# Hybrid attention and MLP layer: turning the normalised MLP input by transposing transfers instead of identity products

## The diff under test

The scaled tile is turned by a transposing transfer from `vn` to `vT` on the sync queue. The identity products and ScalarE's copies of them are gone. The transfer is recorded right behind the tile's `v_scale`, and the first up-projection block is no longer cut into pieces.

```diff
--- before.py
+++ after.py
@@ -1207,17 +1207,13 @@
                 square_sum(i, j)
                 if j == 0 and i >= 2:
                     v_scale(i - 2)
+                    v_tile(i - 2)
 
         def v_scale(i):
             E('dve', 'scalar_tensor_tensor', out=vn[i % 3], in0=h[:, i, :], scalar=hst[3][:, i, 0:1], in1=gmlp, op0=ALU.mult, op1=ALU.mult)
 
         def v_tile(i):
-            vb = vn[i % 3]
-            bi = nbank()
-            ptb = banks[bi][:, :].bitcast(BF16)
-            for c in range(8):
-                E('pe', 'transpose', inc=c == 7, out=ptb[:, c * 128:(c + 1) * 128], in_=vb[:, c * 128:(c + 1) * 128], identity=identb[:, :])
-            E('act', 'copy', out=vT[:, :, i * 128:(i + 1) * 128], in_=ptb.rearrange('p (c t) -> p c t', c=8))
+            P.dma('sp', vT[:, :, i * 128:(i + 1) * 128], vn[i % 3], transpose=True)
 
         def up(fb, tg, cs=(0, 1, 2, 3)):
             su = slot('UP%d' % fb, 8)
@@ -1254,21 +1250,15 @@
             out_tile(i)
             if i == 0:
                 P.dma('sp', gmlp, gmlp_d)
-            if i >= 3:
-                v_tile(i - 3)
         P.dma('sp', gfin, gfin_d)
         done('OUT0')
         done('OUT1')
         inv_rms(15)
-        v_scale(14)
-        up(0, 0, (0, 1))
-        v_tile(13)
-        v_scale(15)
-        up(0, 0, (2, 3))
-        v_tile(14)
-        up(0, 1, (0, 1))
-        v_tile(15)
-        up(0, 1, (2, 3))
+        for i in (14, 15):
+            v_scale(i)
+            v_tile(i)
+        up(0, 0)
+        up(0, 1)
         up(0, 2)
         up(0, 3)
         done('UP0')
```

## The program it belongs to

```python
# x: (8, 2048, 1024) float32; D_FF = 4096
h = h + y @ w_out                               # y: gated merge of the two mixers
v = rms_norm(h, norm_mlp)
h = h + jnp.square(jax.nn.relu(v @ w_up)) @ w_down
return rms_norm(h, norm_final)
```

## Where the time went without the edit

| | us |
|---|---|
| median of 3 runs | 1181.09 |
| lowest and highest | 1180.12 to 1181.48 |
| the profiled execution's own time | 1180.81 |
| its span, slowest core (core 5) | 1179.2 |
| spans of all cores | 1175.8 to 1179.2 |
| busy TensorE, VectorE, ScalarE | 1126.7, 653.2, 623.1 |

### Profiler output for the unedited kernel

One profiled execution on the slowest core, in us unless ns is written; L12 is line 12 of the kernel. 1 busy time (PEld: TensorE's weight loads), 2 busy tenths in 40 slices (PEclk: granted clock), 3 DMA queues, 4 the chain that ended last, 5 costly groups with the idle time before them and its releaser, 6 DMA issues.

```text
span 1179.2 us, 25453 instructions; the slowest of 8 cores (1175.8 to 1179.2 us)
## 1 busy us (share of the span) xinstructions
PE 1126.7 (96%) x8735; PEld 610.7 (52%) x8735; DVE 653.2 (55%) x1482; ACT 623.1 (53%) x1264; POOL 73.0 (6%) x136
## 2 busy tenths in 40 slices
PE   3888989999999999999999999999999999999997
PEld 2455655676575757644444455444444444444443
DVE  2555767655545455544344466356556564747377
ACT  4755888999999999932222366321111212030354
POOL 1000222122110000000000000000000000000000
PEclk9999999999999999999999999999999999999999
DMA  9963000002020034182032222312212111222034
GB/s 201 200 149 62 5 10 9 8 6 44 9 37 6 3 54 83 30 268 36 11 62 36 53 38 46 80 37 36 37 36 37 36 36 36 36 36 37 1 123 164
DMA packets 19228, 65.86 MB, mean 56 GB/s; under 512 B 4416, under 2 KB 5184, under 8 KB 15136
## 3 DMA queue, kind: packets, MB, share of 16 engines
q0 software_dynamic: 5184, 34.15, 16.8%
q1 hardware_dynamic: 13920, 30.08, 8.1%
HBM read 89.38 MB, written 8.39 MB: 83 GB/s over the span
## 4 chain that ended last, share of the span: by engine, by line
PE 89%; DMA 4%; DVE 3%; issue 2%; ACT 1%; DVEq 0%; POOL 0%; ACTq 0%; POOLq 0%; SPq 0%
PE bank L328 89%; DMA RG<-x 4%; DVE RG L328 2%; ACT RG L328 1%; POOL RG L328 0%; DVEq L167 0%; DVE arena L328 0%; DVEq L160 0%; DVE uT L328 0%; ACTq L167 0%; POOLq L167 0%; SPq L167 0%
## 5 line engine op out<-in xcount | busy, mean ns | idle before, releaser
L328 ACT ACTIVATE RG<-bank 128x512 bf16<-128x512 f32 (+3 forms) x888 | 452.0, 618 | 336.4 <-PE bank L328 331.5
L328 PE MATMUL bank<-uT,arena 128*128 128x512 bf16 x2048 | 490.3, 379 | 1.3 <-DVE arena L328 0.9
L328 PE MATMUL bank<-RG 128*128 128x65 bf16 (+8 forms) x3780 | 323.7, 225 | 14.0 <-DVE RG L328 11.2
L328 PEld LDWEIGHTS bank<-uT,arena 128*128 128x128 bf16 x2048 | 199.4, 98 | 213.4 <-issue 1.7
L328 DVE TENSOR_TENSOR RG<-RG,bank 128x512 f32<-128x512 f32 x320 | 218.9, 687 | 144.7 <-PE bank L328 141.5
L328 PE MATMUL bank<-arena,RG 128*128 128x512 bf16 x1280 | 279.5, 379 | 0.0
L328 PEld LDWEIGHTS bank<-RG 128*128 128x128 bf16 (+3 forms) x3780 | 198.7, 97 | 106.8 <-issue 21.9
L328 DVE TENSOR_TENSOR RG<-RG 128x512 bf16<-128x512 f32 (+3 forms) x199 | 118.3, 595 | 154.5 <-ACT RG L328 150.5
L328 PEld LDWEIGHTS bank<-arena,RG 128*128 128x128 bf16 x1280 | 124.8, 98 | 148.1
L328 ACT ACTIVATE RG<-RG 128x512 f32<-128x512 f32 (+3 forms) x149 | 86.8, 586 | 75.6 <-DVE RG L328 46.4
L328 ACT ACTIVATE RG<-bank,prm_s 128x512 f32<-128x512 f32 x64 | 43.9, 687 | 117.5 <-PE bank L328 114.8
(11 more groups left out here) (40 smaller groups left out, 296.8 us busy)
## 6 DMA issues: line engine op xcount, KB each, us to landing
arena<-wall POOLq DMA_DIRECT2D x30, 1024.0 KB, 9.8
RG<-x SPq DMA_DIRECT2D x32, 512.0 KB, 16.6
out<-RG SPq DMA_DIRECT2D x32, 256.0 KB, 2.1
RG<-c_qx SPq DMA_DIRECT2D x8, 144.0 KB
arena<-wall POOLq DMA_DIRECT2D x4, 256.0 KB, 16.1
RG<-wall POOLq DMA_DIRECT2D x1, 1024.0 KB, 13.9
arena<-wall POOLq DMA_DIRECT2D x1, 576.0 KB, 10.8
RG<-c_kx SPq DMA_DIRECT2D x4, 144.0 KB
```

The source lines that it names most:

```text
L328: return P.emit(eng, lambda e, method=method, kw=kw: getattr(e, method)(**kw), ins, outs, inc)
```

## Expected

TensorE, without gaps in the output projection, was taken to set the pace; removing its identity products gave a floor of 1181.1 - 7.2 = 1173.9 us. The forecast was 1174.5 us, range 1173 to 1222.

## Measured

New time over old: 0.9937, so faster.

| | before | after |
|---|---|---|
| median of 6 runs, us | 1181.21 | 1173.69 |
| ratio, 95% interval | | 0.9937 [0.9926, 0.9949] |
| the profiled execution's own time, us | 1180.81 | 1172.47 |
| its span, slowest core (core 5 in both), us | 1179.2 | 1171.0 |

The kernel became 7.5 us faster, 0.6%.

The account below looks back on a forecast made before the run.

Parts of the forecast that it names:

- The main term: Output projection: eight identity products take 0.45 us of TensorE's chain per tile; removing sixteen turns saves 16 x 0.45 = 7.2 us.
- ScalarE's copies: Output projection: ScalarE loses a 0.99 us copy per tile, off the path, since ScalarE and VectorE keep up with TensorE.
- The transfers stay hidden: Sync queue, sixteen 256 KB transfers: 4.1 us allowed each before TensorE waits, 3 us estimated for a turned tile.
- The slow alternative: Sync queue: 1,024 pieces of 0.11 us make 7 us per transfer; TensorE waits 47 us, about 1221 us; slower given 0.42.
- the ring of three scaled tiles: Scaled tiles' buffers before the transfers: allows the same 4.1 us pace, with eight banks between VectorE and TensorE.
- budget of 4.1 us: First scaled tile to the last tile's first reader in the up-projection: (743 - 678) / 16 = 4.1 us per transfer.
- the fast and the slow case: Sync-queue transfers: hidden, or late enough that TensorE waits, about 1221 us; chances 0.52 faster, 0.06 the same, 0.42 slower.

## Afterwards

### Why the prediction was right

**The main term.** It said that TensorE sets the pace where the tiles are turned, that eight identity products take 0.45 us of its stream, and that sixteen turns are worth 16 x 0.45 = 7.2 us. The stage became 7.15 us shorter (117.65 to 110.50 us on the slowest core), and the kernel 7.5 us (1181.21 to 1173.69 us). That the products' own time on TensorE is the cause is shown: with the identity products put back as dead work beside the transfers the kernel took 1180.66 us, ratio 1.000, and the stage 117.66 us; with dead ScalarE copies put back instead, and the first up-projection block cut in pieces as before, it took 1173.65 us and the stage 110.62 us.

**The length of the record is not the cost.** The prediction took the distance between two starts and not the recorded length. A row of eight identity products shows 0.61 us and each one 219 ns, which would make 9.8 us or 28 us of sixteen turns. What counts in a stream without gaps is the distance to the next start, 0.45 us, and that was what came back.

**ScalarE's copies.** It took their 0.99 us per tile as off the path. With dead copies put back the kernel took 1173.65 us, against 1173.69 us without, so they were. Its reason, that ScalarE and VectorE keep up with TensorE, held only at the old pace of 3.90 us per tile: with the identity products gone they take 3.58 us and TensorE 3.45 us. The eight banks took up the 2 us that this makes in sixteen tiles.

**The transfers stay hidden.** It allowed 4.1 us per transfer, from the first scaled tile to the first reader of the last one, and guessed 3 us for one. A transfer lands in 3.1 us, takes the sixteen engines 1.6 us and the queue 1.22 us to issue, and TensorE never waited for one. The guess was close, but it was of the time to landing, and that is not the pace: back to back the transfers follow each other every 1.38 us. With every transfer doubled the output projection kept its length of 55.4 us. With every one tripled, at 4.15 us per tile and more, it kept it too, but only because the banks hid that VectorE waited at the ring.

**The slow alternative.** It put 0.11 us on each 256-byte packet, the average of the queue, and reached 1221 us. A packet took 0.024 us; the average was of packets eight times as large. That transfers which fall behind make TensorE wait is real: with three times the transfers the kernel took 1200.72 us. Most of that wait came by the ring of three scaled tiles and VectorE, which the prediction named but gave no price.

**What the prediction did not see.** Its budget of 4.1 us was an even one, over the whole stage. The tight place is the end, where 2 MB of weights are fetched as soon as the output projection has released its slots. There one transfer took 9.74 us to issue instead of 1.22, and the last tile came 1.5 us or less before TensorE read it. That this was enough is luck: the prediction had no term for it. With the transfers doubled TensorE waited just there (3.3 us on the slowest core), and the kernel took 1178.09 us. That the weights' load holds the transfers is read from the rows: with one, two and three transfers per tile alike a hold of 9.7 us or more begins 1 to 6 us after the first request for these weights, and an early transfer, which fell into the load before that one, is held 3.8 us. It was not tested by moving the load.

**The number.** The forecast of 1174.5 us was 0.8 us from the measured 1173.69 us. The range of 1173 to 1222 us and the 0.42 given to a slower kernel say that the transfers' cost was not known beforehand; the size of the gain was worked out, the choice between the fast and the slow case was a judgement.

### What to carry to other kernels

Where TensorE's stream has no gaps, as here, work moved to idle DMA engines was worth the distance between starts that it took, no more and no less, as long as the transfers landed in time, and the other engines' share of it was worth nothing. Compare the transfers with the time in which the buffers' ring and the first reader allow them, but do it at the stage's end too, where the next stage's weights want the same DMA engines. Look afterwards who is the slower side: here TensorE needs 3.45 us per tile and VectorE with ScalarE 3.58 us, so taking more off TensorE in this stage would soon be worth nothing; no run tried that.

### What the runs showed of the hardware

- A transposing transfer of 128x1024 bf16 from SBUF to SBUF moved as 1,056 packets, nearly all of 256 bytes, each 0.024 us; back to back (the run with tripled transfers, 696 to 711 us) they went at 187 GB/s with the DMA engines full, at best one per 1.38 us. Short stretches of the same transfers went at 284 to 289 GB/s (in after, from 739 us on); why is open. The Trainium skill (DMA: Bandwidth & Descriptors, Latency and other measured facts) gives 261 GB/s for a transposing transfer whose middle dimension is not contiguous, from one kernel; the mean rate measured here is lower, the short stretches are higher.
- Such a transfer held the sync queue for 1.22 us, a plain one 0.33 to 0.53 us. During a load of weights on the GpSimd queue the hold grew to 9.7 us (11.2 with the transfers doubled, 16.1 tripled). A plain transfer behind it on the queue waits too: with the transfers doubled that of `gfin` went out at 739.47 us, in after at 725.05 us.
- In that hold about one 256-byte packet of the transfer moved for each 7.6 KB packet of the weights (208 and 217 in 10 us), while the weights' packets took 95% of the DMA engines' time.
- While TensorE stood 23.3 us, in the run with tripled transfers, its granted clock fell to 0.50, half speed, from 741 to 756 us, and the stage lost 5.3 us beyond the waits themselves.
